# Other buffers at two seams, weighting on GpSimd, and a gather mixed with the first expert units

**Profile.** The page is one execution under the profiler, slowest core; times in us unless marked ns, Lnnn a source line. Parts: engine busy times, 40 slices in busy tenths (PEclk is TensorE's granted clock), DMA queues, the critical chain, the costliest instruction groups (busy, mean ns, idle before and its releaser), DMA issues.

```text
span 1869.5 us, 25450 instructions
## 1 busy us (share of the span) xinstructions
PE 1471.5 (79%) x10904; PEld 991.3 (53%) x10910; DVE 641.2 (34%) x1088; ACT 522.5 (28%) x868; POOL 106.3 (6%) x139
## 2 busy tenths in 40 slices
PE   8999999999999998999886656666555656655665
PEld 7888999887999988887742112111211111111121
DVE  5675444576544557777540000000000000000000
ACT  6445443644434475556430000000000000000000
POOL 0161000011000001032000000000000000000000
PEclk9999999999999999999898788777888777777777
DMA  9533555444455544322599999999999999999997
GB/s 272 163 130 134 184 190 188 159 136 136 158 180 188 185 147 144 112 95 91 195 389 427 428 428 426 429 427 428 427 428 428 427 428 428 426 428 427 428 427 328
DMA packets 138708, 542.05 MB, mean 290 GB/s; under 512 B 10109, under 2 KB 103506, under 8 KB 113906
## 3 DMA queue, kind: packets, MB, share of 16 engines
q1 hardware_dynamic: 138392, 540.46, 73.7%
q0 software_dynamic: 48, 0.13, 0.0%
q10 hardware_dynamic: 170, 0.04, 0.0%
HBM read 539.56 MB, written 1.05 MB: 289 GB/s over the span
## 4 chain that ended last, share of the span: by engine, by line
PE 45%; DMA 44%; DVE 6%; ACT 3%; issue 1%; ACTq 0%; SPq 0%; DVEq 0%
DMA ew<-in_expert_w_up_dram 15%; DMA ew<-in_expert_w_gate_dram 15%; DMA ew<-in_expert_w_down_dram 14%; PE bank L1238 12%; PE bank L1239 11%; PE bank L1240 11%; PE bank L1809 3%; DVE wL L1857 2%; ACT wH L772 2%; PE bank L1834 1%; PE bank L1259 1%; PE bank L1418 1%; PE bank L1672 1%; PE bank L1438 1%; PE bank L1427 1%
## 5 line engine op out<-in xcount | busy, mean ns | idle before, releaser
L1809 PE MATMUL bank<-ew,xeT 128*32 128x512 f32 x2048 | 347.4, 815 | 223.5 <-DMA ew<-in_expert_w_up_dram 122.1
L1857 DVE TENSOR_TENSOR wL<-ring,wH 128x2048 fp32r<-128x2048 f32 (+1 forms) x124 | 283.9, 2290 | 216.7 <-ACT wH L772 216.4
L1809 PEld LDWEIGHTS bank<-ew,xeT 128*32 128x32 f32 x2048 | 65.6, 130 | 489.3 <-DMA ew<-in_expert_w_up_dram 205.0
L1238 PE MATMUL bank<-xH,wH 128*128 128x256 f32 x1040 | 301.3, 290 | 0.6 <-DVE xL L1902 0.4
L772 ACT ACTIVATE wH<-ring 128x2048 fp32r<-128x2048 f32 (+1 forms) x124 | 236.5, 1907 | 223.0 <-PE bank L1240 223.0
L1239 PE MATMUL bank<-xL,wH 128*128 128x256 f32 x1040 | 296.1, 285 | 0.0
L1240 PE MATMUL bank<-xH,wL 128*128 128x256 f32 x1040 | 296.0, 285 | 0.0
L1834 PE MATMUL bank<-ew,tok 128*32 128x256 f32 x2048 | 170.7, 492 | 104.7 <-DMA ew<-in_expert_w_down_dram 97.8
L1238 PEld LDWEIGHTS bank<-xH,wH 128*128 128x128 f32 x1040 | 201.2, 193 | 9.2 <-issue 7.2
L1239 PEld LDWEIGHTS bank<-xL,wH 128*128 128x128 f32 x1040 | 201.3, 194 | 0.9
L1240 PEld LDWEIGHTS bank<-xH,wL 128*128 128x128 f32 x1040 | 201.2, 194 | 0.0
(11 more groups left out here) (344 smaller groups left out, 1845.7 us busy)
## 6 DMA issues: line engine op xcount, KB each, us to landing
ew<-in_expert_w_gate_dram SPq DMA_DIRECT2D x64, 2048.0 KB, 46.0
ew<-in_expert_w_up_dram SPq DMA_DIRECT2D x64, 2048.0 KB, 46.1
ew<-in_expert_w_down_dram SPq DMA_DIRECT2D x63, 2048.0 KB, 46.0
ring<-in_w_gate_up_dram SPq DMA_DIRECT2D x44, 1024.0 KB, 5.1
ring<-in_w_down_dram SPq DMA_DIRECT2D x22, 1024.0 KB, 4.8
ring<-in_w_in_dram SPq DMA_DIRECT2D x22, 1024.0 KB, 5.3
ring<-in_w_out_dram SPq DMA_DIRECT2D x12, 1024.0 KB, 4.9
ring<-in_w_in_fox_dram SPq DMA_DIRECT2D x10, 1024.0 KB, 10.5
```

The source lines that it names most:

```text
L1238: pe.matmul(out, lh, rh, start=start, stop=False)
L1809: mm = pe.matmul(bank[half][32 * j:32 * j + 32, :], xeT[:, k, CAP * e:CAP * e + CAP], w_[:, m, 512 * j:512 * j + 512], start=(k == 0), sto ...
L1857: op = dve.tensor_tensor(split_part(n, 1, c0, c1 - c0), ring[:, slot(n), c0:c1], split_part(n, 0, c0, c1 - c0).bitcast(F32), ALU.subtract)
```

**Old kernel.**

| what | value |
| --- | --- |
| median of 3 runs | 1871.87 us (1869.86 to 1872.16) |
| profiled execution | 1871.27 us, span 1869.5 us |
| TensorE busy, share of span | 79% |
| TensorE waits for gate, up and down weights of the experts | 101.4, 122.1, 97.8 us |
| TensorE waits at the turned tile of the first and second seam | 1.5, 2.3 us |
| GpSimd TENSOR_TENSOR 128x512, mean | 1321 ns |
| GpSimd TENSOR_TENSOR 128x1024, two single ones | 1897, 3943 ns |
| VectorE add or weighting of one piece, 128x512 | 0.68, 0.69 us |
| ScalarE copy of a unit, VectorE subtraction of a unit | 1.9, 2.29 us |

**Task.**

```python
for i in range(2):
    h = h + heads(rms_norm(h, norm_mix[i]), mem) @ w_out[i]
    gu = rms_norm(h, norm_ffn[i]) @ w_gate_up[i]
    h = h + (silu(gu[..., :2816]) * gu[..., 2816:]) @ w_down[i]
x = rms_norm(h, norm_final)
z = rms_norm(x, attn_norm) @ w_in2                  # then MLA and differential attention
...
gate, idx = top_k(swapaxes(softmax(h2 @ router_w), 1, 2), 32)   # 32 tokens for each of 16 experts
xe = h2[idx]
ye = (silu(xe @ w_gate) * (xe @ w_up)) @ w_down * gate
out = x + scatter_add(ye, idx)
```

**Modification.** Two other units get buffers of their own at each seam: the tenth down unit in place of the eleventh, and the first unit of the following projection in place of the second. The low part of that projection's second unit is made behind the first two adds. In the second seam the products with the final norm's weight go from VectorE to GpSimd. The gather of the first eight experts is cut: four of its eight chunks ahead of the first expert unit, two behind that unit, two behind the next.

```diff
@@ -296,22 +296,23 @@
-        SECOND = [proj_u[1][1], U2["c1"]]
-        paired = [n for n in range(NU) if n not in LAST_DOWN + SECOND]
+        TENTH_DOWN = [n - 1 for n in LAST_DOWN]
+        FIRST = [proj_u[1][0], U2["c0"]]
+        paired = [n for n in range(NU) if n not in TENTH_DOWN + FIRST]
...
-            if n in LAST_DOWN:
+            if n in TENTH_DOWN:
                 return (asideH[0], downL)[lo][:, c]
-            if n in SECOND and not lo:
+            if n in FIRST and not lo:
                 return asideH[1][:, c]
...
@@ -693,6 +694,12 @@
+            pool.wait_ge(wfin_in, 16)
+            for i in range(2 * NT):
+                pool.wait_ge(ffn_out[1], i + 1)
+                pool.tensor_tensor(piece(tok, i), piece(h, i), wfin[:, 512 * (i % 2):512 * (i % 2) + 512], ALU.mult)\
+                    .then_inc(fin["w"], 1)
...
@@ -979,9 +986,9 @@
                 high(n + 4)
                 silu(n + 3, 0)
+                high(FIRST[L])
                 hidden_high(FFN_STEPS, 0)
-                high(LAST_DOWN[L] + 1)
-                high(LAST_DOWN[L] + 2)
+                high(FIRST[L] + 1)
...
@@ -1778,10 +1785,10 @@
-            def gather(part_):
+            def gather(part_, ks=range(KD)):
...
-                for k in range(KD):
+                for k in ks:
...
             pe.wait_ge(tok_lo, 2)
-            gather(0)
+            gather(0, range(4))
...
                         mm.then_inc(e_used, 1)
+                        if e == 0 and half == 0 and u < 2:
+                            gather(0, (2 * u + 4, 2 * u + 5))
...
@@ -1990,6 +1999,7 @@
                 add_piece(0, n, done)
                 add_piece(1, n, done)
+                low(FIRST[0] + 1)
                 mean("mix1", 0)
...
-                dve.wait_ge(wfin_in, 16)
-                weigh(0)
-                weigh(1)
+                add_piece(0, n, done)
+                add_piece(1, n, done)
+                low(FIRST[1] + 1)
                 both(0)
                 scaled("attn", tok, attn_x, 0)
-                weigh(2)
+                add_piece(2, n, done)
                 evac_tile("attn", ROW["attn"], 0, ATTN_BANKS, range(4))
-                weigh(3)
+                add_piece(3, n, done)
...
@@ -2187,8 +2191,7 @@
                 gated(n + 3, 0, FFN_STEPS)
-                low(LAST_DOWN[L] + 1)
-                low(LAST_DOWN[L] + 2)
+                low(FIRST[L])
```

More of the change, by code:

```diff
@@ L298, in build @@
         LAST_DOWN = [ffn_u[L] + 3 * FFN_STEPS - 1 for L in range(2)]
-        SECOND = [proj_u[1][1], U2["c1"]]
-        paired = [n for n in range(NU) if n not in LAST_DOWN + SECOND]
+        TENTH_DOWN = [n - 1 for n in LAST_DOWN]
+        FIRST = [proj_u[1][0], U2["c0"]]
+        paired = [n for n in range(NU) if n not in TENTH_DOWN + FIRST]
         asideH = [view(3072, SLOT, split=True), view(10752, SLOT, split=True)]
         downL = view(8704, SLOT, split=True)
-        secondL = [[view(c, SLOT // 2, split=True) for c in (5632, c1)] for c1 in (14336, 2048)]
+        firstL = [[view(c, SLOT // 2, split=True) for c in (5632, c1)] for c1 in (14336, 2048)]
         def split_part(n, lo, c0, width):
             c = slice(c0, c0 + width)
-            if n in LAST_DOWN:
+            if n in TENTH_DOWN:
                 return (asideH[0], downL)[lo][:, c]
-            if n in SECOND and not lo:
+            if n in FIRST and not lo:
                 return asideH[1][:, c]
-            if n in SECOND:
+            if n in FIRST:
                 c = c0 % (SLOT // 2)
-                return secondL[SECOND.index(n)][c0 // (SLOT // 2)][:, c:c + width]
+                return firstL[FIRST.index(n)][c0 // (SLOT // 2)][:, c:c + width]
             return (wH, wL)[lo][:, paired.index(n) % 2, c]
@@ L1854, in low @@
                 dve.wait_ge(w_hi, n + 1 if i is None else i * RING + (n + 1))
-                ends = (0, SLOT // 2, SLOT) if n in SECOND else (0, w.stop)
+                ends = (0, SLOT // 2, SLOT) if n in FIRST else (0, w.stop)
                 for c0, c1 in zip(ends, ends[1:]):
@@ L2003, in final_roots @@
             def final_roots(n, done):
[L2005 to L2009, removed]
                 def both(t):
```

**Predicted.** TensorE was taken to bound the kernel up to about 934 us, then the expert weights' transfers. First seam 1.2, second seam 1.4 and gather 1.9 sum to 4.5 us saved: 1867.4 us, range 1864.9 to 1870.2.

**Effect.** Change in run time: -0.38%.

The changed kernel takes 1863.64 us (median of 5, 1863.21 to 1865.36) against 1871.88 us before (median of 5): the ratio is 0.9962, with a 95% interval of 0.9948 to 0.9975. The profiled execution was the slowest of the five, at 1865.36 us, and lies 5.9 us under the one profiled before.

The account below looks back on a forecast made before the run.

Parts of the forecast that it names:

- Where the time is limited: Whole kernel: TensorE busy almost without pause up to about 934 us, then waiting for expert weights arriving at 428 GB/s.
- Gather, 1.9 us: Ahead of the experts: with half the gather ahead, the first expert unit starts at about 956.5 instead of 958.4 us.
- The two seams, 1.2 and 1.4 us: First seam (end of layer 0): TensorE starts about 1.2 us sooner; second seam: 1.4 us in all, adds 3 us sooner.
- the tenth down unit's own buffers: First seam: the tenth down part no longer waits for a pair buffer, which only fills time in which ScalarE idled.
- the predicted 345.9: First seam: the adds begin at about 345.9 instead of 349.1, as one split moves from ahead of them to behind.
- Clock at the second seam: Second seam: 0.5 to 1.35 us, and up to 2 us more if the clock stays up; counted 1.4 us in all.
- GpSimd, priced at 1.3 to 1.9 us a weighting: Second seam: each weighting goes from 0.69 us on VectorE to 1.3 to 1.9 us on GpSimd.
- the prediction's strongest way to a slower kernel: Second seam: GpSimd products of 3 us or more beside VectorE's split, clock falls longer, gather's gain eaten: 1874 us; slower 0.06.

**Why the prediction was right on the side and wrong on the size.**

**Where the time is limited: right.** The prediction took TensorE as the limit up to about 934 us and the transfers of the expert weights behind it. A kernel that cut only the gather gained 1.8 us in the median and shortened nothing but the last stage ahead of the first expert product.

**Gather, 1.9 us: right.** With the whole gather in front, 32 products (4.08 us together) ran before the first expert unit. Cut to 16 in front, that unit starts after 2.16 us, and its slot goes back to the transfers sooner. The gather alone measured 1.8 us, and in the trace 1.9.

**The two seams, 1.2 and 1.4 us: too small, from a wrong step.** The traces show 2.0 and 2.6 us. The prediction put the gain on the order (the low part of the projection's second unit made behind the first two adds), and said of the tenth down unit's own buffers that they only fill time in which ScalarE idled. It is the other way round. With the old buffers the new order alone gave 0.6 and 0.7 us: the first add began at 346.9 us (347.46 in a program whose first product came 0.6 us later) and not at the predicted 345.9, and the mean of the norm still stood behind the same splits. The buffers gave most. Without them VectorE waited 3.46 us for ScalarE's copy (the high part) of the tenth down unit, came out of its next split too late for the last gated product, and then waited another 1.11 us for the high part of the next unit; TensorE stood 0.25 us ahead of the last down products and 1.55 us at the turned tile of the first seam. With them VectorE waits 1.11 us for TensorE at that product, and TensorE stands at neither place. The idle time ahead of VectorE's splits was in the trace, and the prediction did not follow it to TensorE.

**Clock at the second seam: right in kind, too small.** The prediction allowed up to 2 us for a clock that stays up, but counted only 1.4 us in all for this seam. In the kernel before, TensorE stood 2.26 us and then ran 3.4 us at the 1.2 GHz level (granted clock 0.92 and 0.74 in two stretches of 5 us), and the eight turned products took 1.91 us. In the changed kernel it stood 1.42 us, kept the 2.4 GHz level, and they took 1.09 us. TensorE was busy during those 3.4 us, so about half of them, up to 1.7 us, was lost work; that is an estimate, and it is the larger part of the 2.6 us. It is no accident of one execution: all four traces with the old buffers have pauses of 2.03 to 2.26 us here and 3.4 to 3.5 us at half speed behind them, the one with only the order changed and the one shifted by idle products included; all four with the new buffers have pauses of 0.70 to 1.43 us and a granted clock of 1.00.

**GpSimd, priced at 1.3 to 1.9 us a weighting: wrong where it mattered.** Alone, a weighting took 1.28 us; beside a split of VectorE one took 3.3 us, and a VectorE instruction of one column took 1.24 instead of 0.15 us. With the weighting put back on VectorE (0.69 us each) the pause at the second seam fell further, to 0.70 us, that stage was 0.5 us shorter, and the median was the same (1863.59 us). The condition of the prediction's strongest way to a slower kernel, products of over 3 us, did come true for one of four, but the clock did not fall with it, and it cost about 0.5 us in the trace instead of the kernel's whole gain. The Trainium skill, GPSIMD Engine Reference, section Key points, says that GpSimd shares its interfaces to the on-chip memory with VectorE and is hindered by VectorE instructions with two inputs from there; the trace agrees, since the split has two such inputs: 3.3 us beside it, 1.28 us without.

**A stage that was not in the sum: the differential attention, 2.4 us.** Nothing in it was changed, but it took 103.9 instead of 106.3 us, since TensorE was granted the 1.2 GHz level for 10 instead of 17 us of it. The place of the stage in time fits this, and the contents of the seams do not. The kernel before, with 18 idle products put in ahead, began the stage 3.9 us later in the profile (2.4 us of that from the products), had 7 us at the low level and took 101.6 us. With the old buffers and only the order changed, the stage began at 828.5 us and had 10 us at the low level, as did the changed kernel with the whole gather in front, which began it at the same time. Over eight profiled kernels the stage takes 106.1 to 106.3 us with 17 us at the low level, 103.9 to 104.2 with 10, and 101.4 to 101.6 with 4 to 7. So, as far as one profile of each kernel shows, these 2.4 us are luck of the place and not a merit of the change; the prediction put them at nothing. The Trainium skill, TensorE: Matmul & The Clock Gate, section What's actually happening, says that the hardware's look at TensorE's activity runs freely and does not start anew with a kernel; these traces agree in that the same instructions got different clocks: in two of the eight executions the clock fell in the stretch 70 to 80 us (0.77 and 0.83), where the other six kept 1.00.

**The main cause of the 8.2 us.** The largest part is that the tenth down unit and the next projection's first unit have buffers of their own: ScalarE can copy both earlier, VectorE's splits end before the last gated product is due, TensorE's pauses at both seams shrink, and its clock stays up behind the second. In the traces the seams gain 4.6 us: 1.3 us by the order alone, 3.8 us by the buffers (as the difference of two kernels), less 0.5 us for the move to GpSimd. A kernel with the buffers alone was not run. By the medians, each against the kernel before of its own series, the changed kernel without the gather's cut is 4.45 us faster (interval 2.8 to 6.2) and the gather's cut alone 1.8 us (0.4 to 3.7), together 6.3 us. The remaining 1.9 us would fit the attention's 2.4 us, but they are smaller than these intervals; how the gain divides over the timed executions is not shown, as the clock of a stretch is known for profiled ones alone.

**What to carry to other kernels.**

Read the idle time of the engines that feed the limiting one at a seam, not only the last wait: buffers that let the helpers start earlier were worth more here (3.8 us) than the new order of VectorE's work (1.3 us). Look at the clock behind each pause as well: at the second seam the pause itself shrank by 0.84 us, and the time at half speed behind it, 3.4 us, went away. Before work moves to GpSimd, look at what VectorE does in the same microseconds; a product of 1.28 us became 3.3 us. And when a change shifts a stage with small pauses of TensorE, compare the granted clock of that stage before crediting or blaming the change: 2 to 5 us of 106 hung on it.

**What was not expected of the hardware.**

- With 18 idle products put into the kernel before, the differential attention began 3.9 us later and ran 4.7 us shorter at a higher granted clock, so that the first expert product came at 958.2 us against 958.3. In the median the kernel was 0.9 us slower (0.2 to 3.6 us).
- A pause of TensorE of 2.03 to 2.26 us was followed by 3.4 to 3.5 us at half speed in four of four traces, and one of 0.70 to 1.43 us at the same place by none in four of four.
- A one-column VectorE instruction took 1.24 us instead of 0.15 while GpSimd finished a product, and the split of 2048 columns 2.54 instead of 2.29 us.
- The executions of one kernel spread by 2 to 8 us (1863.21 to 1865.36 for the changed one, 1859.99 to 1868.01 with its weighting on VectorE), so that medians here tell 2 us apart at best, but not 0.5.
